# Mixer C: the bias of every second head is added in PSUM by VectorE, the other head's stays a matmul with the identity

### What does this kernel compute?

```python
s_lat = jnp.einsum('brqhd,brkhd->bhrqk', qg, kg, preferred_element_type=jnp.float32) * scale + bias[None]
s_ctx = jnp.einsum('brqhd,bkhd->bhrqk', qg, k_ctx, preferred_element_type=jnp.float32) * scale
p = jax.nn.softmax(jnp.concatenate([s_lat, s_ctx], axis=-1), axis=-1).astype(v.dtype)
```

### What does the change do?

The second head's bias no longer goes through TensorE. Its scores start their bank themselves; VectorE waits for a step's scores, computes 8 times the bias plus the bank, back into the same PSUM bank, and the exponential waits for that. The instruction that scales a unit's output is put one step later in VectorE's order. The load of a later unit's bias also waits for VectorE.

```diff
             if cbias:
-                for x in range(2):
-                    t = ECt(st.g, x, u0, u0 + 128)
-                    b = bass.AP(t.tensor, t.offset, [list(t.ap[0]), [128, 2], [1, 256]])
-                    pe.matmul(ps[:, 2 * (ip % 2) + x, :], identb[:, :], b, start=True, stop=False)
+                pe.matmul(ps[:, 2 * (ip % 2), :], identb[:, :], bias_of(st, 0), start=True, stop=False)
...
-                                  QT(st.mix, st.j, st.qp * 512 + q0, st.qp * 512 + q0 + n)[p, :], start=not cbias,
-                                  stop=stop)
+                                  QT(st.mix, st.j, st.qp * 512 + q0, st.qp * 512 + q0 + n)[p, :],
+                                  start=x == 1 or not cbias, stop=x == 1 or stop)
...
         def act_exp(act, l, seq, ip):
+            if biased(seq, ip):
+                act.wait_ge(BIA.sem, BIA.at(l, ip))
             act.wait_ge(SCD.sem, SCD.at(l, seq, ip))
...
+        def dve_bias(dve, l, ip):
+            st = STEPS["C"][ip]
+            b = ps[:, 2 * (ip % 2) + 1, :].rearrange("p (a n) -> p a n", a=2)
+            dve.wait_ge(SCD.sem, SCD.at(l, "C", ip))
+            if ip % 7 == 2:
+                dve.wait_ge(s_ec[st.g % 2], 16 * (4 * l + st.g // 2 + 1))
+            dve.scalar_tensor_tensor(out=b, in0=bias_of(st, 1), scalar=8.0, in1=b, op0=ALU.mult, op1=ALU.add).then_inc(
+                BIA.sem, BIA.done(l, ip))
+
         def dve_attention(dve, l, seq):
             n = len(STEPS[seq])
-            for ip in range(n + 3):
-                if ip >= 3 and STEPS[seq][ip - 3].last:
-                    dve_epilogue(dve, l, seq, ip - 3)
+            late = 4 if seq == "C" else 3
+            for ip in range(n + late):
+                if ip < n and biased(seq, ip):
+                    dve_bias(dve, l, ip)
+                if ip >= late and STEPS[seq][ip - late].last:
+                    dve_epilogue(dve, l, seq, ip - late)
...
         def pool_bias(pool, l, g):
                 pool.wait_ge(SCD.sem, SCD.at(l, "C", 7 * (g - 1) - 1))
+                pool.wait_ge(BIA.sem, BIA.at(l, 7 * (g - 1) - 1))
```

More of the change, by code:

```diff
@@ L268, in build @@
         SCD = tally("scores_done")
+        BIA = tally("bias_added")
         PVD = tally("values_done")
@@ L435, in pe_proj, with bias_of @@
                     pe_rotate(pe, l, PROJ[seq][i - 1])
+        def bias_of(st, x):
+            k1, q0, _, _ = st.parts[0]
+            c0, ub = EC_AT[(st.qp, q0 // 256)]
+            u0 = c0 + (6 - 2 * k1 + 8 * st.qp - ub) * 64 + q0
+            t = ECt(st.g, x, u0, u0 + 128)
+            return bass.AP(t.tensor, t.offset, [list(t.ap[0]), [128, 2], [1, 256]])
         def pe_scores(pe, l, seq, ip):
@@ L447, in pe_scores @@
             if cbias:
-                k1, q0, _, _ = st.parts[0]
-                c0, ub = EC_AT[(st.qp, q0 // 256)]
-                u0 = c0 + (6 - 2 * k1 + 8 * st.qp - ub) * 64 + q0
                 if ip % 7 == 2:
                     pe.wait_ge(s_ec[st.g % 2], 16 * (4 * l + st.g // 2 + 1))
-                for x in range(2):
-                    t = ECt(st.g, x, u0, u0 + 128)
-                    b = bass.AP(t.tensor, t.offset, [list(t.ap[0]), [128, 2], [1, 256]])
-                    pe.matmul(ps[:, 2 * (ip % 2) + x, :], identb[:, :], b, start=True, stop=False)
+                pe.matmul(ps[:, 2 * (ip % 2), :], identb[:, :], bias_of(st, 0), start=True, stop=False)
             for kt, q0, n, o in st.parts:
@@ L1039, in dve_subln, with biased @@
             i.then_inc(AND.sem, AND.done("s", l, "A", g))
+        def biased(seq, ip):
+            return seq == "C" and STEPS[seq][ip].parts[0][0] < 8
+        def dve_bias(dve, l, ip):
[6 more added lines that the diff above has]
+                BIA.sem, BIA.done(l, ip))
         def dve_attention(dve, l, seq):
             n = len(STEPS[seq])
-            for ip in range(n + 3):
-                if ip >= 3 and STEPS[seq][ip - 3].last:
-                    dve_epilogue(dve, l, seq, ip - 3)
+            late = 4 if seq == "C" else 3
[4 more added lines that the diff above has]
+                    dve_epilogue(dve, l, seq, ip - late)
                 if subln_due(seq, ip, 10) is not None:
```

### Where does the old version spend its time?

The page is one execution under the profiler, slowest core; times in us unless marked ns, Lnnn a source line. Parts: engine busy times, 40 slices in busy tenths (PEclk is TensorE's granted clock), DMA queues, the critical chain, the costliest instruction groups (busy, mean ns, idle before and its releaser), DMA issues.

```text
span 3436.6 us, 52753 instructions; the slowest of 8 cores (3419.2 to 3436.6 us)
## 1 busy us (share of the span) xinstructions
PE 3079.8 (90%) x18880; PEld 1317.4 (38%) x18880; DVE 1146.3 (33%) x1695; ACT 1770.7 (52%) x2283; POOL 145.2 (4%) x274
## 2 busy tenths in 40 slices
PE   1878999989979889989998889998999788999898
PEld 0323434444432233434443233443444323344343
DVE  1723113432273221443135412243315430234422
ACT  2678673331258958243136895624305788643421
POOL 1000000000000000000000000000000000000000
PEclk9989999999988999999999999999999899999999
DMA  9411653467640133438743004343765200534332
GB/s 185 97 21 26 121 99 58 87 105 144 114 106 1 16 79 67 80 66 143 140 97 87 1 17 108 62 84 69 146 117 110 61 16 20 114 57 78 72 74 74
DMA packets 70423, 276.30 MB, mean 80 GB/s; under 512 B 8736, under 2 KB 19616, under 8 KB 51232
## 3 DMA queue, kind: packets, MB, share of 16 engines
q0 software_dynamic: 41952, 225.00, 37.4%
q1 hardware_dynamic: 28224, 47.93, 4.0%
HBM read 455.94 MB, written 41.94 MB: 145 GB/s over the span
## 4 chain that ended last, share of the span: by engine, by line
PE 62%; ACT 18%; issue 8%; DVE 5%; DMA 4%; another core or an unknown queue 2%; ACTq 0%; DVEq 0%; SPq 0%; POOL 0%; POOLq 0%
ACT pring L757 13%; PE psall L625 13%; PE psall L608 12%; PE psall L570 10%; PE psall L429 6%; PE psall L577 5%; PE psall L461 3%; PE psall L591 3%; PE psall L425 3%; DMA nkT<-stage 2%; PE psall L511 2%; PE psall L456 2%; PE psall L504 2%; PE psall L500 1%
## 5 line engine op out<-in xcount | busy, mean ns | idle before, releaser
L757 ACT ACTIVATE pring<-psall,sm_s 128x1024 bf16<-128x1024 f32 x864 | 915.9, 1118 | 98.7 <-PE psall L461 85.3
L608 PE MATMUL psall<-hT_s,wring 128*128 128x512 bf16 x2048 | 466.0, 387 | 44.6 <-ACT hT_s L679 37.4
L625 PE MATMUL psall<-arena,wring 128*128 128x512 bf16 x2048 | 451.8, 379 | 0.0
L461 PE MATMUL psall<-arena 64*128 64x256 bf16 (+1 forms) x2560 | 349.0, 321 | 65.3 <-DVE arena L940 29.5
L570 PE MATMUL psall<-hT_s,wring 128*128 128x512 bf16 x1536 | 362.9, 379 | 0.0
L511 PE MATMUL psall<-pring,ones 128*64 128x256 bf16 (+1 forms) x2560 | 348.9, 323 | 0.0
L663 ACT ACTIVATE sqb<-xT_s 128x512 bf16<-128x512 f32 x144 | 88.9, 627 | 466.2 <-DVE xT_s L1072 466.2
L608 PEld LDWEIGHTS psall<-hT_s,wring 128*128 128x128 bf16 x2048 | 202.1, 99 | 298.7 <-issue 72.4
L429 PE MATMUL psall<-hT_s,wring 128*128 128x512 bf16 x1344 | 311.6, 385 | 4.6 <-DVE arena L947 4.3
L809 ACT ACTIVATE tf<-psall,sm_s 128x512 f32<-128x512 f32 x192 | 132.0, 687 | 352.8 <-PE psall L570 352.8
L825 ACT ACTIVATE tf<-psall 128x512 f32<-128x512 f32 x256 | 152.3, 595 | 295.6 <-PE psall L608 293.0
(11 more groups left out here) (94 smaller groups left out, 2483.0 us busy)
## 6 DMA issues: line engine op xcount, KB each, us to landing
wring<-w_ff POOLq DMA_DIRECT2D x64, 1024.0 KB, 8.5
wring<-w_mod POOLq DMA_DIRECT2D x48, 1024.0 KB, 13.1
wring<-w_gb POOLq DMA_DIRECT2D x48, 768.0 KB, 6.9
wring<-w_qkv POOLq DMA_DIRECT2D x28, 1024.0 KB, 9.4
arena<-rbx POOLq DMA_DIRECT2D x32, 768.0 KB, 7.4
nkT<-stage SPq DMA_DIRECT2D x72, 256.0 KB, 2.5
nv<-stage SPq DMA_DIRECT2D x64, 256.0 KB, 4.3
wring<-w_o POOLq DMA_DIRECT2D x8, 1024.0 KB, 8.4
```

The lines of the kernel that those rows point to most:

```text
L461: i = pe.matmul(ps[:, 2 * (ip % 2) + x, o:o + n], KT(st.mix, 0 if st.mix == "B" else st.j, kt * 128, (kt + 1) * 128)[p, :], QT(st.mix, st. ...
L608: i = pe.matmul(bank(("F", l, j, h)), wv[:, k, jj * 128:(jj + 1) * 128], hT[:, k, h * 512:(h + 1) * 512], start=k == 0, stop=k == 7)
L625: i = pe.matmul(bank(("E", l, c, h)), wv[:, j, :], arena[:, j * 1024 + h * 512:j * 1024 + (h + 1) * 512], start=j == 0, stop=j == 31)
L757: act.activation(out=pring[:, ip % NP, :, :], in_=ps[:, 2 * (ip % 2):2 * (ip % 2) + 2, :], func=AF.Exp, bias=smc("mb", STEPS[seq][ip].col) ...
```

### How fast was the old version?

| | before |
|---|---|
| time, median of 3 (us) | 3441.67 (3435.38 to 3443.79) |
| profiled execution's own time (us) | 3437.67 |
| its span (us), slowest core | 3436.6 |
| TensorE matmul busy | 3079.8 us, 90% |
| ScalarE busy | 1770.7 us, 52% |
| VectorE busy | 1146.3 us, 33% |
| chain that ended last | PE 62%, ACT 18%, issue 8%, DVE 5%, DMA 4% |
| bias matmuls (L456) | 320, ten in each of 32 units |

### Did it help?

The edit cost 1.3% of the run time.

The kernel with the change takes 3492.77 us (median, 3483.77 to 3494.61) against 3440.99 us (3435.38 to 3443.79). The ratio is 1.0133 with a 95% interval of 1.0097 to 1.0170, so it is slower by 33 to 58 us; the two medians as such lie 51.8 us apart, inside that interval. Some executions of any of these kernels fall into a slower state, in which the cores of one die show a lower granted clock, so the times here and in the experiments are medians of the fast executions alone (with the experiments, 15 of the kernel before: 3439.03 us).

The account below looks back on a forecast made before the run. The loop through two pairs of PSUM banks was taken to bound mixer C: 2.37 - 0.26 + 0.75 + 0.15 = 3.01 us, making a unit 11.1 us, 1.7 more; 54 us over 32 units, taken as 50: 3492 us, range 3467 to 3512.

Parts of the forecast that it names:

- The loop exponential - scores - exponential through two pairs of PSUM banks: Mixer C: an exponential ends, scores two steps on start, their exponential follows; claimed to set the pace, 2.37 us per two steps.
- The loop goes from 2.37 to 3.01 us for two steps: Mixer C's bank loop: minus 0.26 us bias matmul, plus 0.75 VectorE addition, plus 0.15 handover between engines.
- VectorE scales the output ahead of the fifth step's addition: Mixer C, each unit: scaling 0.69 us, then addition 0.75, with two handovers, bring the fifth step 1.69 us later.
- A unit of 11.1 us, 1.7 us more: Seven steps of mixer C: 1.05 + 3.01 + 2.33 + 1.69 + 3.01 us, against 9.41 us before.
- 50 us in all instead of 54: Added time over 32 units: 54 us by the sum, taken as 50 since handovers may be shorter.
- 1.05 + 3.01: Start of a unit: context steps follow each other at 1.05 us; the third step's exponential comes one loop after the first's.
- 2.33 us: Mixer C, after the third step's exponential starts: an exponential of 1.11 us and the denominators' 1.22 us.
- The way to the other side: Mixer C: addition hidden, TensorE gains 5 x 0.26 us a unit, ScalarE bounds it; 3419 us; chance 0.04 of over 0.3% faster.

### Why was the prediction right?

The main cause: VectorE's addition, 0.70 us, and the handover to ScalarE, 0.20 us, stand between a step's scores and its exponential, and for three of a unit's five additions nothing else hides them. Together they cost 2.30 us a unit of seven steps (11.05 against 8.75 us with the second head's bias left out), while the bias matmuls taken out were worth 0.66 (9.41 against 8.75). Most of it is the length of the addition: with it cut to two columns of 512, and every wait and order kept, a unit took 9.48 us and the time was back at that of before (ratio 1.0002, 0.9985 to 1.0020). The kernel went from 3440.99 to 3492.77 us; 3492 us was forecast, with a range of 3467 to 3512. That it came within 1 us is luck, since the interval of the loss is 33 to 58 us.

- *The loop exponential - scores - exponential through two pairs of PSUM banks sets the pace of mixer C.* Right for the kernel after, only in part for the one before. Before, TensorE waited for exponentials 2.9 of 80 us in the first layer's mixer C, and the seventh and third steps' scores came in TensorE's own order. After the change it waited 20.6 of 93 us, and ScalarE's idle time ahead of that layer's exponentials went from 9.6 to 21.0 us, 15.0 of it ended by the addition.
- *The loop goes from 2.37 to 3.01 us for two steps.* After the change it measures 2.98 us, from the fifth to the seventh step's exponential. Two terms were off and cancelled: the addition takes 0.70 us, not 0.75, and the handover 0.20 us, not 0.15. The matmul is worth 0.22 us, not 0.26: with it put back beside the addition a unit grew by 0.43 us, and it is paid twice there. But the same two steps took 2.74 us before, not 2.37. This did no harm, because the forecast added up the unit after the change by itself and took the 9.41 us of before from the trace.
- *VectorE scales the output ahead of the fifth step's addition, and that step comes 1.69 us after the fourth.* It came after 1.69 us, by terms that cancel: 0.60 from the start of the scaling to the addition's, 0.68 for the addition and 0.41 for two handovers, where 0.69, 0.75 and 0.25 were put. With the scaling put one step later 0.50 us of a unit's 1.64 came back (3476.45 us); so this queueing is some third of the loss, and the rest stays with the addition itself.
- *A unit of 11.1 us, 1.7 us more; 50 us in all instead of 54, since the handovers may be shorter.* 11.05 us and 1.64 us, 52 us over 32 units. The handovers were longer than put, not shorter. The third step was reached a little later than the sum had it, 4.15 us after the seventh's exponential instead of 1.05 + 3.01 = 4.06: the second step's scores wait for the seventh's exponential, and the third's then come in TensorE's own order. The next stretch was 2.24 instead of 2.33 us.
- *The way to the other side, where the addition hides behind the other pair's exponential and ScalarE's own work, about 8.7 us a unit, bounds the time at 3419 us.* The addition could not hide: from the end of the fifth step's exponential to the start of the seventh's, in the same pair of banks, scores, addition and two handovers take 1.86 us, and the other pair's exponential only 1.12. And the bound had the wrong reason. With the second head's bias left out altogether, no matmul and no addition, a unit took 8.75 us and the kernel 3422.71 us, near the 3419 named; but ScalarE waited for scores there in three steps of a unit, and by its own pace (about 1.00 us from one exponential to the next, 2.23 with the denominators) it would need some 8.2 us, an estimate. The number came out by chance: TensorE's order was shorter by three matmuls of 0.22 us.

The Trainium skill, in "Perfetto Trace Analysis", section "Optimizing Scalar/DVE Operations", gives a VectorE instruction on PSUM an overhead of about 125 ns of engine time, and says that the latency in a profile is about twice this, since half of it overlaps with the next instruction. This case's rows lie between the two: two columns took 165 ns and 512 took 696 (medians), so 531 / 510 = 1.04 ns a column and about 163 ns besides, against some 250 by that page's factor (an estimate). An overlap shows as well: the addition behind the scaling starts 0.60 us after it, though the scaling's row is 0.69 us long.

That the addition slows other engines by touching PSUM beside them was not tried by itself; the traces show no sign of it: in the first layer's mixer C the exponentials took 1113 ns on average with the addition and 1110 before, and the slowest core's granted clock over the whole run was 0.964 in both.

### What carries over to other kernels?

Before moving work from a busy engine to an idle one, ask whether the work lies between a buffer's producer and its consumer, and count the loop: what is taken out, against what the idle engine needs for it plus one more handover. Here 0.22 us went out and 0.90 came in at each such step, and the buffer rotation could hide only two of a unit's five additions. An instruction of the idle engine that was free until then (the scaling of an output) becomes an obstacle once the new one queues behind it, and its place in the order is worth a run of its own. And an engine whose rows seem unbroken is not yet the bound: a merged row can hold waits, so take the starts one by one before a limit is put down to it.

### What did the runs show of the hardware?

A VectorE addition on PSUM cut from 512 columns to two still takes 165 ns, and 0.20 us pass from its end to the start of the exponential that waits for it: about 0.37 us a link that was still there at two columns. Exponentials over 1,024 columns start about 1.00 us apart where nothing holds the later one, though each is recorded as 1.10 to 1.12 us: the records of consecutive ones overlap by about 0.1 us. An exponential starts 0.23 us after TensorE has gone on from its scores (488.23 to 488.46 in the kernel with no second bias), and scores that wait for a bank start about 0.14 us after the exponential that reads it has ended (482.13 to 482.27 in the kernel with the change).
